# Latent attention: the first two output weight tiles multiplied in eight parts between the later heads

## The diff under test

Eight parts, two weight tiles by two token halves by two column halves, are multiplied one by one at the end of the loop steps 11 to 18, each into the bank up[1]. VectorE adds each part to x one step later, and a part waits until the part before it has been added. The splits of the two tiles that follow into the freed ring slots are placed in steps 16 and 20 of the loop on ScalarE and VectorE. From head 8 on all heads are turned into up[0], and in every step TensorE waits for the copy of the head before ahead of turning the next head, where it waited behind it. After the loop only the third and fourth tiles are left, in the order they had, and they start the acc banks.

```diff
@@ -286,6 +286,7 @@
         qk_ready = sem("qk_ready")
         headT_done = sem("headT_done")
         headT_ready = sem("headT_ready")
+        part_done, part_added = sem("part_done"), sem("part_added")
         scores_done = sem("scores_done")
         nmax_ready = sem("nmax_ready")
         exp_ready = sem("exp_ready")
@@ -456,6 +457,9 @@
         YA_STEP = 11
 
 
+        PARTS = [(j, t, h) for j in range(2) for t in range(NT) for h in range(2)]
+        PART_STEP = 11
+
         KINDS = {"ws": 2, "k": 1, "hid": 2, "pair": 4, "b": 2, "": 1}
         GROUPS = [("av", "pair", (2, 3), 0, 1), ("bc", "ws", (0,), 0, 1)]
         GROUPS += [(name, "ws", (b,), 0, 1) for name, b in (("aq0", 1), ("aq1", 0), ("ak0", 1), ("ak1", 0), ("q0", 1),
@@ -826,8 +830,9 @@
                         copy_turned(i - 4)
                     if 0 <= i - 6 < MH and (i - 6) % 2:
                         o_hi((i - 6) // 2)
-                for j in range(2):
-                    consumed(n0 + 5 + j)
+                    if i in (PART_STEP + 5, PART_STEP + 9):
+                        act.wait_ge(part_done, seen.next(part_done, 4))
+                        split_hi(n0 + 5 + (i - PART_STEP - 5) // 4 + RING)
                 late.append(n0 + 7)
                 owed.append(n0 + 8)
 
@@ -1404,7 +1409,8 @@
                 for i in range(MH + 7):
                     if i < MH:
                         dve.wait_ge(headT_done, seen.next(headT_done))
-                        nc.vector.tensor_copy(headT[i % 2][0:QKH, :], up[i % 2][0:QKH, :]).then_inc(headT_ready, 1)
+                        nc.vector.tensor_copy(headT[i % 2][0:QKH, :], up[i % 2 if i < 8 else 0][0:QKH, :]
+                                              ).then_inc(headT_ready, 1)
                     if 0 <= i - 1 < MH:
                         score_unit(i - 1, [qscale[:, MH * t + i - 1:MH * t + i] for t in range(NT)], near, far)
                     if 0 <= i - 2 < MH:
@@ -1413,9 +1419,15 @@
                         consumed(n0 + 2 + (i - 3) // 2)
                     if 0 <= i - 6 < MH and (i - 6) % 2:
                         o_lo((i - 6) // 2)
+                    if 0 <= i - 1 - PART_STEP < len(PARTS):
+                        _, t, h = PARTS[i - 1 - PART_STEP]
+                        cols = slice(512 * h, 512 * h + 512)
+                        dve.wait_ge(part_done, seen.next(part_done))
+                        nc.vector.tensor_tensor(x[:, t, cols], x[:, t, cols], up[1][:], ALU.add).then_inc(part_added, 1)
+                        dve.wait_ge(part_added, seen.next(part_added))
+                    if i in (PART_STEP + 5, PART_STEP + 9):
+                        split_lo(n0 + 5 + (i - PART_STEP - 5) // 4 + RING)
                 dve.wait_ge(turned, seen.next(turned, DEEP))
-                for j in range(2):
-                    consumed(n0 + 5 + j)
                 late.append(n0 + 7)
                 owed.append(n0 + 8)
                 pending.append(1.0)
@@ -1804,14 +1816,14 @@
                 if not stop:
                     last.then_inc(tile_used, 1)
 
-            def down_half(n, lh, ll, t, stop):
+            def down_half(n, lh, ll, t, stop, start=False):
 
                 wh, wl = tview(w_hi[n % RING], 2, D), tview(w_lo[n % RING], 2, D)
                 for h in range(2):
                     for k in range(2):
                         cols = slice(512 * h, 512 * h + 512)
                         last = matmul3(acc[2 * t + h][:], lh[:, k, t * P:(t + 1) * P], ll[:, k, t * P:(t + 1) * P],
-                                       wh[:, k, cols], wl[:, k, cols], False, stop and k == 1)
+                                       wh[:, k, cols], wl[:, k, cols], start and k == 0, stop and k == 1)
                     if stop:
                         last.then_inc(acc_done, 1)
                 return last
@@ -2038,7 +2050,7 @@
                 pe.wait_ge(kf_ready, seen.next(kf_ready))
 
                 def turn_head(h):
-                    b = h % 2
+                    b = h % 2 if h < 8 else 0
                     for i, v in enumerate((Q, KF)):
                         for t in range(NT):
                             last = pe.transpose(up[b][0:QKH, i * TOK + t * P:i * TOK + (t + 1) * P], v[:, t, h, :], ident)
@@ -2055,26 +2067,45 @@
                     if h % 2:
                         last.then_inc(o_done, 1)
 
+                def part(p):
+
+                    j, t, h = PARTS[p]
+                    n = n0 + 5 + j
+                    if p:
+                        pe.wait_ge(part_added, seen.next(part_added))
+                    if t == 0 and h == 0:
+                        pe.wait_ge(lo_ready, seen.next(lo_ready))
+                        pe.wait_ge(olo_ready, olo_before + 2 * j + 2)
+                    wh, wl = tview(w_hi[n % RING], 2, D), tview(w_lo[n % RING], 2, D)
+                    cols, tok = slice(512 * h, 512 * h + 512), slice(t * P, (t + 1) * P)
+                    for k in range(2):
+                        last = matmul3(up[1][:], xT_hi[:, 2 * j + k, tok], xT_lo[:, 2 * j + k, tok], wh[:, k, cols],
+                                       wl[:, k, cols], k == 0, k == 1)
+                    last.then_inc(part_done, 1)
+
+                olo_before = seen.n.get(olo_ready.name, 0)
                 for i in range(MH + 5):
+                    if 0 <= i - 1 < MH:
+                        pe.wait_ge(headT_ready, seen.next(headT_ready))
                     if i < MH:
                         turn_head(i)
                     if 0 <= i - 1 < MH:
-                        pe.wait_ge(headT_ready, seen.next(headT_ready))
                         scores(i - 1, headT[(i - 1) % 2][0:QKH, 0:TOK], headT[(i - 1) % 2][0:QKH, TOK:2 * TOK])
                     if 0 <= i - 4 < MH:
                         turn_unit(i - 4)
                     if 0 <= i - 5 < MH:
                         values(i - 5)
+                    if 0 <= i - PART_STEP < len(PARTS):
+                        part(i - PART_STEP)
                 pe.wait_ge(nmax_ready, seen.next(nmax_ready, 2))
+                pe.wait_ge(part_added, seen.next(part_added))
+                downs = [(n0 + 5 + j, xT_hi[:, 2 * j:2 * j + 2], xT_lo[:, 2 * j:2 * j + 2]) for j in range(4)]
+                pe.wait_ge(lo_ready, seen.next(lo_ready))
+                down_half(*downs[2], 0, False, True)
+                pe.wait_ge(lo_ready, seen.next(lo_ready))
                 pe.wait_ge(olo_ready, seen.next(olo_ready, 2))
-                downs = [(n0 + 5 + j, xT_hi[:, 2 * j:2 * j + 2], xT_lo[:, 2 * j:2 * j + 2]) for j in range(4)]
-                for j in range(2):
-                    pe.wait_ge(lo_ready, seen.next(lo_ready))
-                    down_matmuls(*downs[j], j == 0, False)
-                for j in (2, 3):
-                    pe.wait_ge(lo_ready, seen.next(lo_ready))
-                    down_half(*downs[j], 0, j == 3)
-                down_half(*downs[2], 1, False).then_inc(tile_used, 1)
+                down_half(*downs[3], 0, True)
+                down_half(*downs[2], 1, False, True).then_inc(tile_used, 1)
                 residuals[0] += 1
                 turn_x(0)
                 down_half(*downs[3], 1, True)
```

## The computation

```python
def mla_mixer(x, cos, sin, w_a, q_norm, w_uq, kv_norm, w_ukv, q_gain, k_gain, w_o):
    ...
    scale = QK_HEAD ** -0.5
    outs = []
    for blk in range(s // Q_BLOCK):
        q0, end = blk * Q_BLOCK, (blk + 1) * Q_BLOCK
        qb = q[:, :, q0:end]
        kb, vb = k[:, :, :end], v[:, :, :end]
        sc = jnp.einsum("bhqd,bhkd->bhqk", qb, kb).astype(jnp.float32) * scale
        mask = jnp.arange(end)[None, :] <= jnp.arange(q0, end)[:, None]
        sc = jnp.where(mask[None, None], sc, -jnp.inf)
        p = jax.nn.softmax(sc, axis=-1).astype(vb.dtype)
        outs.append(jnp.einsum("bhqk,bhkd->bhqd", p, vb))
    o = jnp.concatenate(outs, axis=2)
    o = o.transpose(0, 2, 1, 3).reshape(bsz, s, MLA_HEADS * V_HEAD)
    return o @ w_o
```

## Baseline

| | us |
|---|---|
| median of 3 runs | 3337.27 (3333.67 to 3338.55) |
| the profiled execution, its own time | 3334.06 |
| its span | 3332.2 |
| TensorE (PE) busy | 3223.2 (97%) |
| VectorE (DVE) busy | 1826.9 (55%) |
| ScalarE (ACT) busy | 1527.2 (46%) |
| GpSimd (POOL) busy | 184.3 (6%) |
| share of TensorE in the chain that ended last | 87% |

### Its profile

One profiled execution on the slowest core, in us unless ns is written; L12 is line 12 of the kernel. 1 busy time (PEld: TensorE's weight loads), 2 busy tenths in 40 slices (PEclk: granted clock), 3 DMA queues, 4 the chain that ended last, 5 costly groups with the idle time before them and its releaser, 6 DMA issues.

```text
span 3332.2 us, 38749 instructions
## 1 busy us (share of the span) xinstructions
PE 3223.2 (97%) x15951; PEld 2687.3 (81%) x15951; DVE 1826.9 (55%) x2403; ACT 1527.2 (46%) x1931; POOL 184.3 (6%) x297
## 2 busy tenths in 40 slices
PE   8999999979999999999999999999999999999998
PEld 6888888867888887878888888987788788977886
DVE  5466455574455455454565454654654645645545
ACT  4344444454444344343444343465543534555434
POOL 0000000031000000021000000012100000122000
PEclk9999999989999999999999999999999999999999
DMA  6555555533556545565556555654454555734553
GB/s 209 189 177 177 190 175 193 184 108 103 188 193 197 182 151 177 189 204 182 179 170 202 185 181 189 184 154 127 148 197 170 171 190 169 199 120 129 188 187 113
DMA packets 315836, 576.18 MB, mean 173 GB/s; under 512 B 45385, under 2 KB 114076, under 8 KB 315532
## 3 DMA queue, kind: packets, MB, share of 16 engines
q1 hardware_dynamic: 313132, 566.71, 52.7%
q0 software_dynamic: 2384, 6.64, 0.7%
q10 hardware_dynamic: 144, 0.35, 0.0%
HBM read 571.53 MB, written 1.09 MB: 172 GB/s over the span
## 4 chain that ended last, share of the span: by engine, by line
PE 87%; DVE 6%; ACT 4%; issue 1%; DMA 1%; POOL 1%; SPq 0%; DVEq 0%; ACTq 0%
PE up L1762 19%; PE up L1764 19%; PE up L1763 19%; PE acc L1762 8%; PE acc L1764 8%; PE acc L1763 8%; DVE w_lo L1017 3%; ACT w_hi L583 2%; PE up L2125 1%; DVE xT_lo L1129 1%; POOL units L2492 1%; PE acc L1859 0%; ACT xT_hi L648 0%; PE acc L2350 0%; DMA raw<-in_ffn_up 0%
## 5 line engine op out<-in xcount | busy, mean ns | idle before, releaser
L1017 DVE TENSOR_TENSOR w_lo<-raw,w_hi 128x2048 fp32r<-128x2048 f32 x543 | 1234.0, 2274 | 1283.3 <-ACT w_hi L583 1274.8
L583 ACT ACTIVATE w_hi<-raw 128x2048 fp32r<-128x2048 f32 x543 | 1032.8, 1904 | 1379.7 <-PE up L1764 986.4
L1762 PE MATMUL up<-w_hi,xT_hi 128*128 128x512 f32 (+1 forms) x2620 | 1031.1, 394 | 33.0 <-DVE xT_lo L1129 19.5
L1763 PE MATMUL up<-w_lo,xT_hi 128*128 128x512 f32 (+1 forms) x2620 | 1022.6, 390 | 0.0
L1764 PE MATMUL up<-w_hi,xT_lo 128*128 128x512 f32 (+1 forms) x2620 | 1022.5, 390 | 0.0
L1762 PEld LDWEIGHTS up<-w_hi,xT_hi 128*128 128x128 f32 x2620 | 494.8, 189 | 141.4 <-issue 22.2
L1764 PEld LDWEIGHTS up<-w_hi,xT_lo 128*128 128x128 f32 x2620 | 495.0, 189 | 102.4
L1763 PEld LDWEIGHTS up<-w_lo,xT_hi 128*128 128x128 f32 x2620 | 495.0, 189 | 98.8
L1762 PE MATMUL acc<-w_hi,ff_hi 128*128 128x512 f32 x1216 | 481.1, 396 | 1.4 <-DVE ff_lo L1156 1.4
L1764 PE MATMUL acc<-w_hi,ff_lo 128*128 128x512 f32 x1216 | 474.1, 390 | 0.0
L1763 PE MATMUL acc<-w_lo,ff_hi 128*128 128x512 f32 x1216 | 473.3, 389 | 0.0
(11 more groups left out here) (317 smaller groups left out, 2338.4 us busy)
## 6 DMA issues: line engine op xcount, KB each, us to landing
raw<-in_ffn_down SPq DMA_DIRECT2D x88, 1024.0 KB, 4.9
raw<-in_ffn_gate SPq DMA_DIRECT2D x80, 1024.0 KB, 5.1
raw<-in_ffn_up SPq DMA_DIRECT2D x80, 1024.0 KB, 5.1
raw<-in_ffn_wi SPq DMA_DIRECT2D x80, 1024.0 KB, 5.2
raw<-in_ffn_wo SPq DMA_DIRECT2D x44, 1024.0 KB, 4.9
raw<-in_w_in SPq DMA_DIRECT2D x38, 1024.0 KB, 5.1
raw<-in_conv_w_in SPq DMA_DIRECT2D x24, 1024.0 KB, 5.1
raw<-in_w_in SPq DMA_DIRECT2D x44, 256.0 KB, 4.6
```

The source lines that it names most:

```text
L583: nc.scalar.activation(w_hi[n % RING][:, 0:c], raw[n % RING][:, 0:c], ACT.Copy).then_inc(hi_ready, 1)
L1017: nc.vector.tensor_tensor(w_lo[n % RING][:, 0:c], raw[n % RING][:, 0:c], w_hi[n % RING][:, 0:c].bitcast(F32), ALU.subtract).then_inc(lo_re ...
L1762: pe.matmul(ps, lh, rh, start=start, stop=False)
L1763: pe.matmul(ps, lh, rl, start=False, stop=False)
```

## Timing with the edit

New time over old: 1.0043, so close to no change.

The changed kernel takes 3349.48 us (median of 6 runs, 3348.01 to 3355.55) against 3337.36 us before: 1.0043 of the time before, with a 95% interval from 1.0032 to 1.0054. (The ratio is an estimate of its own over these runs, and not the quotient of the two medians, which is 1.0036.) It is slower by some 12 us, and lies outside the range forecast.

The account below looks back on a forecast made before the run. TensorE was taken to set the pace, with nearly 5 us of waits to fill. Terms of -4 + 3.3 + 1.2 + 2 gave about +2.5 us: 3339.5 us predicted, from 3334.5 to 3344.5.

Parts of the forecast that it names:

- one term: In the loop: heads turned only once the copy before them is done, and eight more waits, put at 2 us.
- the seventh part's stop: Seventh part waits for the sixth's add, behind a tile's split on VectorE: TensorE stops for 2.5 to 4 us.
- the slow side: A stop of TensorE could also lower the granted clock, as 0.83 behind this projection; that gives 3344 us.
- about 5 us at most could be filled, and 4 us gained: TensorE's gaps between 738 and 776 us, 3.8 and 1.1 us, are all that can be filled; best case 4 us gained.
- the eight parts are the old 48 matmuls in another place: No new matmul work: 10.9 us leave the stretch behind the loop and come back as eight blocks of 1.36 us.
- this wait might hide in the drain that was idle anyway: Strongest other side: the split's wait overlaps with the idle drain, the filled gaps win, time about 3334 us.
- turning a head only once the copy before it is done: In the head loop: put at 2 us together with eight more waits.
- the second tile's split holds up the fourth weight tile by 1 to 1.5 us: Second split delays the last heads' split, which the fourth weight tile needs: another 1 to 1.5 us.
- the end stays as it is: Behind the loop: the third and fourth tiles run in the same order, so no change.

## Review

### Why the prediction was right in direction and wrong in size: one term a third of what it measured, and the clock left out of the sum

The main cause of the 12 us: in the loop's later steps TensorE waits for VectorE to add the part before, which frees the one bank that the parts share. These are 10.0 us in six waits. Behind two of these stops TensorE works 9.5 us at a granted clock of about 0.50, the lower of its two levels (1.2 GHz in place of 2.4). The adds are late because they stand in VectorE's queue behind work that itself waits. That is shown by order alone: with the adds moved directly behind the copy of the turned head, and the splits of the next two weight tiles moved behind the last add, the same parts, adds, splits and bank took 3334.4 us, 0.9994 of the time before (0.9985 to 1.0002).

- **The step that failed.** The forecast counted eight adds, "one waited for by each next part", and put everything that they cost beside the seventh part's stop inside 2 us, together with the single bank for turned heads. The five other waits for adds took 6.8 us: 2.68 us ahead of the third and of the fifth part, and 0.4 to 0.5 us ahead of the second, the fourth and the sixth. The forecast took the duration of an add (0.68 us; measured 0.69 us) and did not walk VectorE's queue. In every other loop step two heads are finished and split, by ScalarE into a high part and then by VectorE into the low part, and VectorE's split stands ahead of the add. Its data were there: in the step that was read, the two heads' values were finished at 758.1 us and the part to be added at 760.2 us. But ScalarE's split stood behind an exponential, which waited for the maxima of that step's scores, and so the add began only at 764.4 us. With the adds alone moved ahead of the scores and the heads' split, five of the six waits went and the kernel took 3342.0 us in place of 3349.5 us.
- The Trainium skill (Perfetto Trace Analysis, "Tensor Engine Instruction (MATMUL, LD_WEIGHTS)") says that ScalarE, VectorE and GpSimd work their queues off strictly in order. The trace agrees: VectorE was idle for 1.62 us with a finished part to add.
- **The clock.** That a stop could lower it was named for the slow side, at 3344 us, and stood outside the sum. In the profiled execution it came: 3.4 us at 0.50 behind a stop of 2.68 us, 6.1 us at 0.51 behind the one of 3.27 us, together about 4.7 us by estimate; the mean granted clock of all its executions, 0.9872 against 0.9887 before, gives about 5 us. The price put on it there, 4.5 us above the forecast, is close to that, but no working led to it. With the mis-sized waits on top, the time left the range.
- That about 5 us at most could be filled, and 4 us gained: the mechanism was right, the gain smaller. Of the 4.9 us of old waits only 3.5 us lay behind the start of the first part's step, where a part can fill them. With no wait for an add left, the stretch from there to the third tile went from 32.98 to 30.47 us, 2.5 us, and 1.35 us of it were given back at the fourth tile.
- That the eight parts are the old 48 matmuls in another place: right, 160 matmuls in that stretch on both sides.
- That the seventh part waits 2.5 to 4 us behind a tile's split: right, 3.27 us. That this wait might hide in the drain that was idle anyway did not come about.
- That turning a head only once the copy before it is done costs something within those 2 us: not seen in the time. The single bank and the earlier wait alone, in the kernel before, took 0.9998 of its time (0.9989 to 1.0007); the trace shows 1.4 us.
- That the second tile's split holds up the fourth weight tile by 1 to 1.5 us: that wait was 0.34 us in the changed kernel and with the tile splits alone moved, and 1.09 us with the adds moved, alone or together with the splits.
- That the end stays as it is: nearly, 14.0 us became 14.6 us.

Moving the two tile splits alone gave 3344.8 us (1.0019 to 1.0040 of the time before), with a stop of 1.24 us left ahead of the seventh part. Neither edit alone clears that stop, since either the tile's split or the heads' split is still in front of the add. What decides whether the clock falls behind a stop of this size stays open.

### What to carry to other kernels

A short operation that frees a buffer for TensorE costs what stands ahead of it in its engine's queue, not its own duration: for each step write down the queue in order, and ask of each entry ahead of it what it waits for. Put the operation that another engine waits for ahead of those that wait for results of the same step; here that order, with the tile splits behind the adds, was worth 15 us against the changed kernel with not one operation less, which brought it level with the kernel before and not clear of it. A stop of TensorE is then to be priced with the slower clock that may follow it.

### What the runs showed that was not expected

Stops of the same length were not followed by the same clock. In the changed kernel a stop of 2.68 us (762.4 to 765.1 us) was followed, after 1.1 us at full clock, by 3.4 us at 0.50; a second of 2.68 us was not. With the tile splits alone moved, two stops of 2.69 us left the clock at 1.00 throughout. Two longer ones, 3.27 us in the changed kernel and 3.80 us with the adds alone moved, were followed by matmuls at a clock of 0.51 over 6.1 us and of 0.59 over 4.2 us.

A shorter stop shows the same. Ahead of the next feed-forward stage TensorE waits 1.92 us in every trace. Behind it the clock was 0.51 in the trace of the kernel before and full in that of the changed one, with nearly the same share of DMA; with the adds alone moved it was 0.64, and in the other three traces full (windows of the kernel before, then of the changed one):

```profile
796.80:800.20 3.40, 3.40 (x8) 2.70 (x9) 2.08 (x6) 1.15 (x2) 0.00 (x0) 0.51 0.88 301
```

```profile
811.68:815.08 3.40, 3.40 (x18) 2.87 (x19) 2.09 (x6) 1.15 (x2) 0.00 (x0) 1.00 0.87 301
```

Much of the scatter between executions of one kernel goes with this clock. Of 29 executions of the kernel before, the eight with a granted clock of 0.990 over the whole of it took 3331.2 to 3333.8 us, and the three with 0.987 took 3340.3 to 3343.0 us.
